# GpSimd's subtraction of a weight panel: one instruction of 2048 columns in place of four of 512

**Profiler page.** The page is one execution under the profiler, slowest core; times in us unless marked ns, Lnnn a source line. Parts: engine busy times, 40 slices in busy tenths (PEclk is TensorE's granted clock), DMA queues, the critical chain, the costliest instruction groups (busy, mean ns, idle before and its releaser), DMA issues.

```text
span 3673.6 us, 44914 instructions
## 1 busy us (share of the span) xinstructions
PE 3466.9 (94%) x16338; PEld 2807.7 (76%) x16338; DVE 1590.4 (43%) x2423; ACT 1409.2 (38%) x1842; POOL 1447.3 (39%) x1100
## 2 busy tenths in 40 slices
PE   7999999999999999999889998999997899989997
PEld 5788778887788778887668876777676688767875
DVE  5624232226623332237741444434577414344335
ACT  3644232224734232223352444333343624343333
POOL 3333444443333444444213343444342233434442
PEclk9999999999999999999899999999998999999999
DMA  3112222222212222222101121222221021212221
GB/s 133 63 70 80 92 89 95 93 103 81 69 69 92 92 82 102 91 102 72 69 35 69 69 95 68 93 91 92 79 72 68 35 81 70 92 57 94 101 91 57
DMA packets 43810, 298.47 MB, mean 81 GB/s; under 512 B 4816, under 2 KB 5456, under 8 KB 8592
## 3 DMA queue, kind: packets, MB, share of 16 engines
q1 hardware_dynamic: 41696, 291.52, 22.3%
q10 hardware_dynamic: 1968, 4.94, 0.4%
HBM read 294.34 MB, written 2.10 MB: 81 GB/s over the span
## 4 chain that ended last, share of the span: by engine, by line
issue 59%; POOL 31%; PE 8%; DVE 1%; ACT 1%; POOLq 0%; DVEq 0%; ACTq 0%
POOL w_lo L309 31%; PE ps L423 3%; PE ps L425 3%; PE ps L424 3%; POOLq L305 0%; PE ps L505 0%; DVE arena L1625 0%; ACT arena L1098 0%; DVE x L1660 0%; DVE arena L1648 0%; ACT y_hi L1117 0%; POOLq L307 0%; DVE tmp L1453 0%; ACT x L1416 0%; DVE x L1897 0%
## 5 line engine op out<-in xcount | busy, mean ns | idle before, releaser
L309 POOL TENSOR_TENSOR w_lo<-w_raw,w_hi 128x512 fp32r<-128x512 f32 x1096 | 1447.1, 1351 | 2184.8 <-ACT w_hi L922 2184.8
L423 PE MATMUL ps<-x_hi,w_hi 128*128 128x512 f32 x2752 | 1100.7, 400 | 26.5 <-DVE x_lo L1438 20.0
L425 PE MATMUL ps<-x_hi,w_lo 128*128 128x512 f32 x2752 | 1080.2, 392 | 0.0
L424 PE MATMUL ps<-x_lo,w_hi 128*128 128x512 f32 x2752 | 1079.7, 392 | 0.0
L922 ACT ACTIVATE w_hi<-w_raw 128x2048 fp32r<-128x2048 f32 x274 | 522.4, 1907 | 515.4 <-PE ps L425 515.4
L423 PEld LDWEIGHTS ps<-x_hi,w_hi 128*128 128x128 f32 x2752 | 522.4, 190 | 161.1 <-issue 30.7
L425 PEld LDWEIGHTS ps<-x_hi,w_lo 128*128 128x128 f32 x2752 | 521.6, 190 | 111.4
L424 PEld LDWEIGHTS ps<-x_lo,w_hi 128*128 128x128 f32 x2752 | 522.6, 190 | 106.3 <-issue 2.4
L423 PE MATMUL ps<-y_hi,w_hi 128*128 128x512 f32 x1248 | 493.3, 395 | 22.6 <-DVE x L1660 13.0
L424 PE MATMUL ps<-y_lo,w_hi 128*128 128x512 f32 x1248 | 489.1, 392 | 0.0
L425 PE MATMUL ps<-y_hi,w_lo 128*128 128x512 f32 x1248 | 488.5, 391 | 0.0
(11 more groups left out here) (184 smaller groups left out, 3156.3 us busy)
## 6 DMA issues: line engine op xcount, KB each, us to landing
w_raw<-stream SPq DMA_DIRECT2D x274, 1024.0 KB, 4.8
x<-x_t SPq DMA_DIRECT2D x4, 512.0 KB, 5.7
rotary<-rot ACTq DMA_DIRECT2D x4, 512.0 KB, 3.6
y_t<-x SPq DMA_DIRECT2D x8, 256.0 KB, 2.1
ct<-consts ACTq DMA_DIRECT2D x2, 770.0 KB, 4.8
arena<-pos ACTq DMA_DIRECT2D x2, 256.0 KB, 3.5
vec<-vectors ACTq DMA_DIRECT2D x4, 116.0 KB, 2.4
ct<-consts ACTq DMA_DIRECT2D x1, 128.0 KB, 3.5
```

Of the source, the lines that this page charges most:

```text
L309: ins = nc.gpsimd.tensor_tensor(WL[:, s, c:c + S], RAW[:, s, c:c + S], WH[:, s, c:c + S].bitcast(F32), ALU.subtract)
L423: pe.matmul(ps, wh, xh, start=(k == 0), stop=False)
L424: pe.matmul(ps, wh, xl, start=False, stop=False)
L425: return pe.matmul(ps, wl, xh, start=False, stop=last)
```

**Timings so far.**

- median of three runs: 3675.37 us (3674.58 to 3677.98)
- profiled execution, its own time: 3675.37 us
- span of the profile: 3673.6 us
- mean granted TensorE clock: 0.975
- PE busy: 3466.9 us (94%)
- DVE busy: 1590.4 us (43%)
- ACT busy: 1409.2 us (38%)
- POOL busy: 1447.3 us (39%), of it L309: 1447.1 us in 1096 instructions, mean 1351 ns

**Task.**

```python
def hybrid_layer(x, g_mix, w_in, sinks, w_a, w_b, w_out, g_mlp, w_up, w_down):
    h = rmsnorm(x, g_mix)
    z = h @ w_in
    aq, ak, av, rq, rk, rv, rg, ga, gb = jnp.split(z, SPLIT_POINTS, axis=-1)
    aq = rope_half(aq.reshape(B, S, N_Q_HEADS, HEAD_DIM), pos)
    ...
    ya = sliding_window_sink_attention(aq, ak, av, sinks) @ w_a
    ...
    r = chunkwise_retention(rq, rk, rv)
    ...
    mixed = jax.nn.sigmoid(ga) * ya + jax.nn.sigmoid(gb) * yb
    x = x + mixed @ w_out
    h2 = rmsnorm(x, g_mlp)
    return x + jnp.square(jax.nn.relu(h2 @ w_up)) @ w_down
```

**Patch.** The loop over four pieces of 512 columns becomes one instruction over all 2048 columns of the slot. The operands, the element count, the engine and the semaphore stay.

```diff
             with pool.Fori(0, NPANELS // 2) as i:
                 for s in range(2):
                     pool.wait_ge(hi_ready, 2 * i + s + 1)
-                    for c in range(0, PANEL, S):
-                        ins = nc.gpsimd.tensor_tensor(WL[:, s, c:c + S], RAW[:, s, c:c + S], WH[:, s, c:c + S].bitcast(F32),
-                                                      ALU.subtract)
-                    ins.then_inc(lo_ready, 1)
+                    nc.gpsimd.tensor_tensor(WL[:, s, :], RAW[:, s, :], WH[:, s, :].bitcast(F32), ALU.subtract)\
+                        .then_inc(lo_ready, 1)
```

**After the run.** Run time went up by 1.1%.

The median of four runs each rose from 3674.97 to 3713.26 us, a ratio of 1.0108 (95% interval 1.009 to 1.0126). One instruction per panel made GpSimd itself faster and the kernel 38 us slower.

The account below looks back on a forecast made before the run. The prediction took TensorE, busy 94% of the span, to bound the kernel. Half of 39 us of attention delay, plus a few us from other stages, less about 5 us given back, made +15 us: 3690 us, range 3668 to 3716.

Parts of the forecast that it names:

- w_lo hardly bounds TensorE: Throughout the kernel: the multiplies waited only 5.7 us in all for w_lo, the weight loads a similar amount.
- a faster GpSimd gives back some 5 us: GpSimd's panel subtraction: three starts saved per panel, 274 times, give back at most some 5 us of waits for w_lo.
- one long hold replaces several short ones: VectorE during a panel's subtraction: one hold of some 4.4 us instead of 3.0 us of delay, 1.4 us more per disturbed panel.
- the feed-forward stages hide it: Feed-forward stages: most of VectorE's added delay stays hidden because TensorE works panels ahead; no size was given.
- 28 panels fall into the attentions and half of their delay shows: The four attentions: some 28 panels at 1.4 us are 39 us, of which half should show on the path.
- other stages add a few us: Stages outside the attentions and feed-forward: VectorE's added delay costs a few us more.
- the softmax's many short ones: Attention stages: TensorE waits for VectorE's softmax, 48.7 us in one group, and there the delay lands on the path.
- The case against itself: VectorE meets long pieces less often, total delay falls by a third, w_lo waits vanish: about 3660 us; faster had chance 0.15.

**Why the prediction had the direction and the mechanism right, and the size wrong.**

The prediction's sum was +15 us, 3690 us; the kernel became 38.3 us slower, 3713.3 us. The main cause of the 38 us is that one long GpSimd subtraction holds up a VectorE instruction on two SBUF tensors to its end. A hold lasts up to 4.3 us with one piece of 2048 columns, 2.2 with two, 1.1 with four and 0.7 with eight (once 0.9). The sum of VectorE's delays rose from 134 to 276 us, and TensorE waited for VectorE where it had nothing else to do: its idle time grew by 35.4 of the 42.5 us between the two traces. With only a column left of each subtraction, all but the first two, the delays were gone (3.0 us) and the kernel took 3633.5 us; with four pieces in just 20 panels ahead of the two top-k attentions it took 3694.6 us, and with four pieces in just 16 panels of the first block's attentions 3699.3. So undoing the change in these two places gives back 18.6 and 14.0 of the 38.3 us.

The Trainium skill (page "SBUF — State Buffer", section "SBUF: two separate sides") says that GpSimd and VectorE's instructions with two SBUF inputs share a port pair under an exclusive lock, kept for the whole instruction. The traces agree: a multiply of 0.69 us took 4.95 us when it met a subtraction of 5.05 us near its start.

- **That w_lo hardly bounds TensorE, and that a faster GpSimd gives back some 5 us: right.** The moments in which a product or a weight load waited for w_lo fell from 8.2 us to 3.3.
- **That one long hold replaces several short ones and costs 1.4 us more per disturbed panel: right in kind, somewhat high in size.** In a stretch of the first attention, 3.0 us of delay became 4.26 us in one hold, 1.2 us more. The single piece was expected to take about 5 us and took 4.61, partly because the 5.28 us read as four undisturbed pieces had an add of VectorE across their start; the median of four pieces over all panels is 5.05 us.
- **That the feed-forward stages hide it: right where the stage runs steadily.** The four-piece kernel's stretch from 500 to 800 us (length, then busy us of TensorE, its weight loads, VectorE, ScalarE, GpSimd):

```profile
500.00:800.00 300.00, 300.00 (x1325) 248.57 (x1324) 81.78 (x111) 86.16 (x88) 144.84 (x112) 1.00 0.27 95
```

and the one-piece kernel's:

```profile
500.00:800.00 300.00, 300.00 (x1324) 247.94 (x1323) 99.13 (x116) 87.92 (x91) 124.32 (x27) 1.00 0.26 92
```

VectorE is busy 17 us longer and TensorE does not stop at all.

- **That 28 panels fall into the attentions and half of their delay shows, 19.5 us: mis-sized.** GpSimd began 22 subtractions there, 14 in the first block's two and 8 in the top-k ones. The first block's attentions lost 12.7 us, 0.9 us a panel, and nothing of it was hidden: VectorE's instructions took 6.2 us longer in each of the two, TensorE came 5.9 and 6.8 us later. Inside the top-k attentions nothing was lost (-0.9 and -1.5 us). So the four attentions cost 10.3 us where the sum had 19.5.
- **That other stages add a few us: this step failed.** In the sum of +15 us, 19.5 less 5, only half a us is left for them, and no reason was given for so little; they cost about 32 us in the trace. Ahead of each top-k attention VectorE rotates and weighs for about 80 us, then selects, and TensorE's first scores already waited 11.8 us for it. VectorE is last to arrive there, so its delays reach TensorE in large part: its instructions took 14.0 us longer and TensorE came 8.0 us later at each of two places, 16 us, which the sum left out. The one-piece kernel's VectorE in this stage:

```profile
1734.16 5.20 DVE L1784 SCALAR_TENSOR_TENSOR arena<-tmp,stats,arena 128x256 f32<-128x256 f32 x2
...
1747.41 5.01 DVE L1447 TENSOR_TENSOR arena<-arena,scratch 128x512 f32<-128x512 f32 x1
...
1761.64 4.94 DVE L1445 TENSOR_TENSOR arena<-arena,rotary 128x512 f32<-128x512 f32 x1
```

Three panels in a row, and a fourth at 1776.5 us, meet a rotation or a weighing at their start. The sign was in the waits before the change: a wait of 11.8 us for VectorE at the first scores (24.9 us in four waits), where the prediction looked only at the softmax's many short ones. The start, the norms, recurrences and other stages added another 16.2 us in the trace, of 107 us by which VectorE's instructions took longer there; what the waits for w_lo gave back is already taken off in that. No run isolated these stages, and the 16.2 us hold differences between executions: the traced one was 4.7 us above the median, and by the medians 5.7 us of the 38.3 lie outside the two places that were undone. What these stages cost stays open within that.

- **The case against itself, that VectorE meets a long piece less often and its delay falls by a third: it fell out the other way.** The delayed instructions of VectorE did fall, from 195 to 110, but one was held 2.5 us on average instead of 0.7, so the sum doubled.

Finer pieces are no way out either: with eight pieces the delays fell to 100 us, and GpSimd's added starts let the waits for w_lo grow to 25.8 us from 8.2; the kernel took 3683.9 us, 8 us more than with four.

**What to carry to other kernels.**

In these runs the length of GpSimd's subtraction set how long VectorE's two-tensor instructions were held, so merging GpSimd's instructions to save starts can cost the kernel more through VectorE than it saves on GpSimd: here 179 us less GpSimd work made it 38 us slower. To price it, look for stages where TensorE's long waits end with VectorE, whatever the instruction, and count VectorE's delays there: 12.4 us of them cost 12.7 us in the first block's attentions, 28.0 cost 16.0 ahead of the top-k attentions. Where TensorE has other work they cost little: 107 us cost about 16 in all other stages, and nothing in the steady feed-forward stretch. Of one, two, four and eight pieces four was best here, because the holds shrink with the piece while every further start delays the end of the panel: GpSimd was busy 1268 us with one piece and 1641 with eight.

**What the runs showed of the hardware.**

A start of GpSimd's subtraction costs 0.19 us: four medians of 1291 ns are 5.16 us, one piece takes 4.61, and the difference is three starts of 0.186 us. The run with one column shows the same directly (minimum, median, longest in ns):

```profile
L316 POOL TENSOR_TENSOR w_lo<-w_raw,w_hi x272: 189/190/664, 41.5 to 3589.3; 128x1 fp32r<-128x1 f32 x136
```

Not every VectorE instruction is held. In the one-piece kernel, while GpSimd subtracts

```profile
1809.42 4.61 POOL L308 TENSOR_TENSOR w_lo<-w_raw,w_hi 128x2048 fp32r<-128x2048 f32 x1 [6.29 <-ACT w_hi L920]
```

the top-k selection's search for maxima, on one tensor, keeps its 0.56 us:

```profile
1811.30 0.56 DVE L1802 MAX8 stats<-arena 128x8 f32<-128x384 f32 x1
```

One tensor alone is not the rule, though. A tensor_scalar on two columns of statistics, 0.17 us elsewhere, was held for 1.54 us; it ended at 1853.57 us, 0.03 us after the subtraction that had begun at 1849.01:

```profile
1851.86 1.71 DVE L1513 TENSOR_SCALAR stats<-stats 128x2 f32<-128x2 f32 x1
```
